# Gate units of the merge moved ahead of its barrier, branch results and weights loaded in other pieces

### What does this kernel compute?

```python
h = rmsnorm(x, norm_pre)                       # per core: 2048 x 1024
proj = einsum('bld,de->ble', h, w_in)          # z_ssd, xbc, dt, q, k, v, z_sb, gates
y = gated_group_rmsnorm(ssd_scan(...), z_ssd, ssd_norm, 2)
y_ssd = einsum('ble,ed->bld', y, w_ssd_proj)
o = stick_breaking(q, k, v)                    # 16 heads of 64
y_sb = einsum('ble,ed->bld', o * silu(z_sb), w_sb_proj)
g_ssd, g_sb = split(sigmoid(gates + b_gate))
merged = g_ssd * y_ssd + g_sb * y_sb
return x + rmsnorm(einsum('bld,de->ble', merged, w_out), norm_post)
```

### What does the change do?

Six things change. (1) Eight of the 32 z_sb units (quarters 2 and 3 of the first four feature groups) are computed during the last head pair, as filler work, and parked raw in f32 in SBUF that is free by then. (2) Four more are computed by TensorE between the point at which the fence's list is taken and its wait. (3) Branch results come back by quarters instead of whole head pairs first; branch weights by 128 columns instead of 512; the gate weights of d = 0 are requested after the fifth of the merge's SiLUs. (4) SiLU results go to 20 buffers instead of 2, and the multiplications of quarters 2 and 3, and the last two each of 0 and 1, are placed in d = 0. (5) At the first fence two value units run after its list is taken. (6) The statistics of the second input tile are placed after the first tile's scaling, and one empty step is dropped from the last SSD step list.

```diff
+    zunits = [(j, g) for g in (2, 3) for j in range(4)]
+    def zsb_raw():
+        for u, (j, g) in enumerate(zunits):
+            ...
+            for c in range(8):
+                K.op("pe", ... matmul(ps[bank][:], lhsT=wt[:, c, j * 128:j * 128 + 128], rhs=hT[:, c, g * 512:(g + 1) * 512], ...))
+                if c < 7:
+                    yield 512
+            K.op("dve", lambda e, ap=ap, bank=bank: e.tensor_copy(out=ap, in_=ps[bank][:]), r=[B_ps[bank]], w=bufs)
+            yield 512
 def bg_step(cur, budget):
         bg_credit[0] += budget
         while bg_credit[0] > 0:
             k_ = len(done)
+            if k_ == len(bg_order) and cur == 7 and pre_w:
+                n_ = next(zgen, None)
+                ...
+                bg_credit[0] -= n_
+                continue
...
-    a_stats(1)
...
-        if 0 <= t + 2 < NT and t >= 0:
+        if t + 2 < NT:
             a_stats(t + 2)
...
-    K.fence()
+    last = K.fence_list()
+    need(("v", 0, 4))
+    K.fence_wait(last)
...
-                    ex_ = ex_ + [[(ev_of[NT - 1],)]]
+                    ex_ = ex_[1:] + [[(ev_of[NT - 1],)]]
...
-        if not pre_w and len(done) == len(bg_order):
+        if "zsb0" not in pre_w and len(done) >= len(bg_order) - 16 and not (len(done) == len(bg_order) - 16 and bg_mid[0]):
             pre_w["zsb0"] = load_w([(C_ZSB, 512)])
+        if "zsb1" not in pre_w and len(done) == len(bg_order):
             pre_w["zsb1"] = load_w([(C_ZSB + 512, 512)])
...
-    K.fence()
+    for _ in zgen:
+        pass
+    last = K.fence_list()
+    zrest = [(0, j, g) for g in (0, 1) for j in range(4)] + [(1, j, g) for g in range(4) for j in range(4)]
+    ...
+    for _ in range(4):
+        zsb_mm()
+    K.fence_wait(last)
...
-    for hp in range(8):
-        K.dma("sp", ogG[:, :, hp, :], og_dr[hp]...)
     for g in range(4):
+        K.dma("sp", ogG[:, g, :, :], og_dr...[:, :, g * 512:(g + 1) * 512], ...)
         K.dma("sp", ynT[:, 4 * g:4 * g + 4, :], ...)
-    for hf in range(2):
-        cs_ = slice(hf * 512, (hf + 1) * 512)
-        K.dma("pool", wA[:, :, cs_], wssd_v[:, :, cs_], w=[B_wA[hf]])
-        K.dma("pool", wB[:, :, cs_], wsb_v[:, :, cs_], w=[B_wB[hf]])
+    def load_ab(d):
+        if d < 8:
+            cs_ = slice(d * 128, (d + 1) * 128)
+            K.dma("pool", wA[:, :, cs_], wssd_v[:, :, cs_], w=[B_wA[d]])
+            K.dma("pool", wB[:, :, cs_], wsb_v[:, :, cs_], w=[B_wB[d]])
+    load_ab(0)
...
+    for n in range(len(zrest)):
+        i2, j, g = zrest[n]
+        zsb_silu(ps[n % 4][:], [B_ps[n % 4]], 4 * i2 + j, g)
+        if zdone[0] < len(zrest):
+            zsb_mm()
+        if n == 4:
+            wt0 = load_w([(C_G, 128), (C_G + 1024, 128)])
+        for g_ in (0, 1):
+            while len(gq[g_]) > 2:
+                zsb_gate(g_)
+        if n >= 8 and nraw < 8:
+            ...
+            zsb_silu(ap, bufs + B_mg, j, g)
+    load_ab(1)
...
     for d in range(8):
-        wt, bw = load_w([(C_G + d * 128, 128), (C_G + 1024 + d * 128, 128)])
+        wt, bw = load_w([(C_G + d * 128, 128), (C_G + 1024 + d * 128, 128)]) if d else wt0
+        load_ab(d + 2)
...
         for g in range(4):
+            while d == 0 and gq[g]:
+                zsb_gate(g)
```

More of the change, by code:

```diff
@@ L127, in fence, with fence_list @@
     def fence(self):
+        self.fence_wait(self.fence_list())
+    def fence_list(self):
         last = []
@@ L134, in fence, with fence_wait @@
         last += [o for o in self.dlast if o is not None]
+        return last
+    def fence_wait(self, last):
         for n in self.ENG:
@@ L329, in build @@
     m0 = mark()
-    dkeep = sb("dkeep", [128, 2, NT, 16])
-    exa = sb("exa", [128, 3, NT, 16])
     B_exa = Buf()
@@ L334, in build @@
     B_dx = Buf()
-    qT = [sb("qT%d" % i, [128, L], BF16) for i in range(2)]
+    qT, kT, vtok = [], [], []
+    for i in range(2):
+        qT.append(sb("qT%d" % i, [128, L], BF16))
+        kT.append(sb("kT%d" % i, [128, L], BF16))
+        vtok.append(sb("vtok%d" % i, [128, NT, 256], BF16))
+    dkeep = sb("dkeep", [128, 2, NT, 16])
+    exa = sb("exa", [128, 3, NT, 16])
     B_q = [[Buf() for _ in range(4)] for _ in range(2)]
-    kT = [sb("kT%d" % i, [128, L], BF16) for i in range(2)]
     B_k = [[Buf() for _ in range(4)] for _ in range(2)]
-    vtok = [sb("vtok%d" % i, [128, NT, 256], BF16) for i in range(2)]
     B_v = [[Buf() for _ in range(NT)] for _ in range(2)]
@@ L430, in bg_one @@
         return n_
+    zraw = [(qT[0][:, 1024 * a:1024 * a + 1024].bitcast(F32), B_q[0][2 * a:2 * a + 2]) for a in range(2)]
+    zraw += [(kT[0][:, 1024 * a:1024 * a + 1024].bitcast(F32), B_k[0][2 * a:2 * a + 2]) for a in range(2)]
+    zraw += [(vtok[0][:, 4 * a:4 * a + 4, :].bitcast(F32).rearrange("p a b -> p (a b)"), B_v[0][4 * a:4 * a + 4]) for a in range(4)]
+    zunits = [(j, g) for g in (2, 3) for j in range(4)]
+    def zsb_raw():
+        for u, (j, g) in enumerate(zunits):
+            wt, bw = pre_w["zsb0"]
+            ap, bufs = zraw[u]
+            bank = aux()
+            for c in range(8):
+                K.op("pe", lambda e, c=c, j=j, g=g, bank=bank, wt=wt: e.matmul(
+                    ps[bank][:], lhsT=wt[:, c, j * 128:j * 128 + 128], rhs=hT[:, c, g * 512:(g + 1) * 512],
+                    start=(c == 0), stop=(c == 7)), r=list(bw) + hT_bufs(g), w=[B_ps[bank]])
+                if c < 7:
+                    yield 512
+            K.op("dve", lambda e, ap=ap, bank=bank: e.tensor_copy(out=ap, in_=ps[bank][:]), r=[B_ps[bank]], w=bufs)
+            aux_done(bank)
+            yield 512
+    zgen = zsb_raw()
     def bg_step(cur, budget):
@@ L435, in bg_step @@
             k_ = len(done)
+            if k_ == len(bg_order) and cur == 7 and pre_w:
+                n_ = next(zgen, None)
+                if n_ is None:
+                    bg_credit[0] = 0
+                    return
+                bg_credit[0] -= n_
+                continue
             if not (bg_mid[0] or (k_ < len(bg_order) and bg_order[k_] < cur + 2)):
@@ L1205, in build, with zsb_mm @@
         run_micro(queue.pop(0))
-    K.fence()
+    for _ in zgen:
+        pass
+    last = K.fence_list()
+    zrest = [(0, j, g) for g in (0, 1) for j in range(4)] + [(1, j, g) for g in range(4) for j in range(4)]
+    zdone = [0]
+    def zsb_mm():
+        i2, j, g = zrest[zdone[0]]
+        wt, bw = pre_w["zsb%d" % i2]
+        bank = zdone[0] % 4
+        zdone[0] += 1
+        proj_feat(wt, bw, j * 128, g, bank)
+    for _ in range(4):
+        zsb_mm()
+    K.fence_wait(last)
     release(m0)
@@ L1217, in build @@
     B_og = [[[Buf() for _ in range(4)] for _ in range(2)] for _ in range(8)]
-    B_wA = [Buf(), Buf()]
-    B_wB = [Buf(), Buf()]
+    B_wA = [Buf() for _ in range(8)]
+    B_wB = [Buf() for _ in range(8)]
     wssd_v = wssd_d.rearrange("(c p) e -> p c e", p=128)
@@ L1222, in build @@
     wout_v = wout_d.rearrange("(c p) e -> p c e", p=128)
-    for hp in range(8):
-        K.dma("sp", ogG[:, :, hp, :], og_dr[hp].rearrange("p (g l) -> p g l", g=4), r=B_ogd[hp], w=[B_og[hp][a][Q] for a in range(2) for Q in range(4)])
     for g in range(4):
+        K.dma("sp", ogG[:, g, :, :], og_dr.rearrange("h p l -> p h l")[:, :, g * 512:(g + 1) * 512],
+              r=[B_ogd[hp][g] for hp in range(8)], w=[B_og[hp][a][g] for hp in range(8) for a in range(2)])
         K.dma("sp", ynT[:, 4 * g:4 * g + 4, :], yn_dr.rearrange("t p f -> p t f")[:, 4 * g:4 * g + 4, :],
@@ new lines, in build, with zsb_silu, zsb_gate @@
+    load_ab(0)
+    NSZ = 20
+    szt = [sb("szt%d" % i, [128, 512], BF16)[:] for i in range(4)]
+    szt += [mergedT[:, 4 + i // 4, (i % 4) * 512:(i % 4) * 512 + 512] for i in range(16)]
+    B_szt = [Buf() for _ in range(NSZ)]
+    szfree = list(range(NSZ))
+    gq = [[], [], [], []]
+    def zsb_silu(ap, r, hp, g):
+        k_ = szfree.pop(0)
+        K.op("act", lambda e: e.activation(out=szt[k_], in_=ap, func=AF.Silu), r=r, w=[B_szt[k_]])
+        gq[g].append((k_, hp))
+    def zsb_gate(g):
+        k_, hp = gq[g].pop(0)
+        ogb_ = [B_og[hp][0][g], B_og[hp][1][g]]
+        K.op("dve", lambda e: e.tensor_tensor(out=ogG[:, g, hp, :], in0=ogG[:, g, hp, :], in1=szt[k_], op=ALU.mult),
+             r=ogb_ + [B_szt[k_]], w=ogb_)
+        szfree.append(k_)
@@ new lines, in build @@
+    nraw = 0
+    wt0 = None
+    for n in range(len(zrest)):
[9 more added lines that the diff above has]
+        if n >= 8 and nraw < 8:
+            j, g = zunits[nraw]
+            ap, bufs = zraw[nraw]
+            nraw += 1
+            zsb_silu(ap, bufs + B_mg, j, g)
@@ L1269, in build @@
     for d in range(8):
-        wt, bw = load_w([(C_G + d * 128, 128), (C_G + 1024 + d * 128, 128)])
+        wt, bw = load_w([(C_G + d * 128, 128), (C_G + 1024 + d * 128, 128)]) if d else wt0
+        load_ab(d + 2)
         if d == 5:
-            K.dma("pool", wA[:, :, 0:512], wout_v[:, :, 0:512], w=[B_wA[0]])
-            K.dma("pool", wB[:, :, 0:512], wout_v[:, :, 512:1024], w=[B_wB[0]])
```

(8 more changed lines are left out.)

### What did one profiled run look like?

One profiled execution on the slowest core, in us unless ns is written; L12 is line 12 of the kernel. 1 busy time (PEld: TensorE's weight loads), 2 busy tenths in 40 slices (PEclk: granted clock), 3 DMA queues, 4 the chain that ended last, 5 costly groups with the idle time before them and its releaser, 6 DMA issues.

```text
span 1349.9 us, 22896 instructions; the slowest of 8 cores (1338.3 to 1349.9 us)
## 1 busy us (share of the span) xinstructions
PE 1246.0 (92%) x7113; PEld 517.9 (38%) x7236; DVE 827.2 (61%) x1389; ACT 854.3 (63%) x1078; POOL 106.7 (8%) x188
## 2 busy tenths in 40 slices
PE   2899999999999999999999999988779899999997
PEld 1444544333334333344333334333224344444443
DVE  2359874776786787687679668866622132333356
ACT  3627762898888889888888988887843212122232
POOL 2300010001000101000000000010010000100023
PEclk9999998999999999999999999998689899999999
DMA  9745564413131213223112120152039711261363
GB/s 233 147 81 94 95 126 118 102 38 85 32 85 38 60 57 54 69 52 60 59 36 66 38 69 32 54 100 52 13 67 209 162 17 16 21 90 16 117 227 156
DMA packets 119956, 109.35 MB, mean 81 GB/s; under 512 B 68256, under 2 KB 100384, under 8 KB 119840
## 3 DMA queue, kind: packets, MB, share of 16 engines
q1 hardware_dynamic: 67680, 83.51, 20.0%
q0 software_dynamic: 52160, 24.38, 15.8%
HBM read 103.81 MB, written 28.44 MB: 98 GB/s over the span
## 4 chain that ended last, share of the span: by engine, by line
PE 69%; ACT 14%; issue 7%; DMA 5%; DVE 3%; POOL 1%; ACTq 0%; DVEq 0%; POOLq 0%; SPq 0%
PE ps L311 16%; PE ps L1067 10%; ACT spF L1107 8%; PE ps L1055 8%; PE ps L1073 7%; PE ps L1128 5%; PE ps L1310 4%; PE ps L1279 4%; PE ps L1284 4%; PE ps L396 4%; PE ps L317 3%; ACT spD L1107 3%; DMA wst<-w_in 3%; PE ps L377 2%; DMA wz<-w_in 2%
## 5 line engine op out<-in xcount | busy, mean ns | idle before, releaser
L1107 ACT ACTIVATE wtb<-ps 128x1024 bf16<-128x1024 f32 (+2 forms) x320 | 283.5, 895 | 105.0 <-PE ps L1055 75.6
L311 PE MATMUL ps<-hT,wst 128*128 128x512 bf16 x1125 | 259.5, 384 | 13.0 <-DMA yn_feat<-ynst 6.6
L1055 PE MATMUL ps<-qT,kT 64*128 64x512 bf16 (+3 forms) x1280 | 211.8, 360 | 34.2 <-ACT spF L1107 13.0
L1107 ACT ACTIVATE spF<-ps 128x1024 bf16<-128x1024 f32 x192 | 182.6, 1029 | 2.8 <-PE ps L1055 2.4
L311 PEld LDWEIGHTS ps<-hT,wst 128*128 128x128 bf16 x1152 | 113.6, 99 | 149.7 <-issue 20.2
L1293 ACT ACTIVATE gs<-ps,bgate 128x512 f32<-128x512 f32 x64 | 44.0, 687 | 172.5 <-PE ps L311 142.3
L396 PE MATMUL ps<-hT,wst 128*128 128x512 bf16 x496 | 151.2, 383 | 1.0 <-issue 0.3
L1073 PE MATMUL ps<-Ssum,cb 128*128 128x512 bf16 (+1 forms) x511 | 142.7, 361 | 0.1
L1296 DVE TENSOR_TENSOR tt<-ps,gs 128x512 f32<-128x512 f32 x64 | 44.3, 692 | 159.5 <-ACT gs L1293 159.5
L1055 PEld LDWEIGHTS ps<-qT,kT 64*128 64x128 bf16 x1280 | 56.1, 93 | 192.3 <-issue 187.8
L1092 DVE TENSOR_TENSOR Ssum<-Ssum,spF 128x1024 bf16<-128x1024 bf16 x168 | 115.5, 688 | 11.0 <-DVE Ssum L1092 5.6
(11 more groups left out here) (124 smaller groups left out, 1489.6 us busy)
## 6 DMA issues: line engine op xcount, KB each, us to landing
seg<-cs_rows SPq DMA_DIRECT2D x32, 512.0 KB, 3.7
wst<-w_in POOLq DMA_DIRECT2D x32, 256.0 KB, 5.4
wst<-w_in POOLq DMA_DIRECT2D x5, 1024.0 KB, 13.2
region<-x SPq DMA_DIRECT2D x8, 512.0 KB, 14.1
xmore<-x SPq DMA_DIRECT2D x8, 512.0 KB, 14.6
sz_rows<-zst SPq DMA_DIRECT2D x32, 128.0 KB, 4.0
xs_rows<-xst SPq DMA_DIRECT2D x16, 256.0 KB, 3.2
xsc<-xs_rows SPq DMA_DIRECT2D x16, 256.0 KB, 3.1
```

Of the source, the lines that this page charges most:

```text
L311: K.op("pe", lambda e, c=c: e.matmul(ps[bank][:], lhsT=wt[:, c, coff:coff + 128], rhs=hT[:, c, g * 512:(g + 1) * 512], start=(c == 0), sto ...
L1055: K.op("pe", lambda e, a_=a_, pr=pr: e.matmul(ps[b0 + a_][:, q0:512], lhsT=kT[par][pr, c * 128:(c + 1) * 128], rhs=qT[par][pr, qs:qs + nq] ...
L1107: K.op("act", lambda e: e.activation(out=dst, in_=psall[:, b0:b0 + 2, q0:512], func=fn), r=[B_ps[b0], B_ps[b0 + 1]], w=[bd])
```

### How fast was the old version?

| | before |
|---|---|
| median of runs | 1351.39 us (lowest 1350.38) |
| profiled execution | 1351.43 us, span of its slowest core 1349.9 us |
| spans of the eight cores | 1338.3 to 1349.9 us, granted clock 0.976 to 0.982 |
| PE busy | 1246.0 us (92%) |
| ACT, DVE busy | 854.3 us (63%), 827.2 us (61%) |
| first unit of the merge starts | 1000.81 us |
| unit of the merge, start to start (1078.84 to 1080.56) | 1.72 us |
| first 15 matmuls of the merge | 4.53 us |
| 16 gate matmuls after the wait for weights, and later ones | 6.39 us, 3.62 us |
| ACT table load, SiLU of one unit | 1.28 us, 0.60 us |
| PEclk from 952 to 970 us | 0.53 |

### What happened to the run time?

Change in run time: -1.2%.

The changed kernel takes 1334.6 us (1334.24 to 1335.38), against 1351.39 us before; the ratio is 0.9884 with a 95% interval of 0.9867 to 0.9902, which is 15.7 us. The ratio is that of the fast executions alone, since in some executions, two of the five of the kernel before among them, some cores show a lower granted clock and take longer. Measured again on another chip it is 0.9894 (0.9876 to 0.9912). The profiled execution has 1334.6 us and a slowest core of 1332.8 us.

What follows compares the result with a forecast made beforehand. TensorE was taken to set the time where the change acts; savings of 26.3 us less 10.4 us of stalls and 1 us of clock gave net minus 15 us, 1336 us, 8 times in 10 between 1327 and 1345 us.

Steps and rivals of the forecast that it cites:

- three waits of TensorE: Waits of 6.6 us at the merge's barrier, 4.5 us for the first gate weights and 2.9 us at the first barrier.
- barrier of the merge: Four gate units, 6.9 us, run ahead of TensorE's wait: minus 5.0 us, and minus 1.2 us for the half-speed restart.
- eight units, net: Eight units, 13.8 us, move into the last head pair, 3.5 us of them in full exponential phases: minus 10.3 us.
- gate weights: At the merge, weights are fetched during the units: minus 4.5 us, and minus 2.8 us for their own restart.
- first barrier and what comes ahead of the last pair: The first barrier, whose wait cost 2.9 us, gives about 2.5 us; the order of the first statistics changes little.
- given back in d = 0: Multiplications queue behind VectorE's addition: TensorE stalls 4.3 us in two quarters, 1.8 us before the second; 1 us for clock.
- full exponential phases: Last head pair: TensorE is busy 13.45 of 14 us there; some 16 of the 64 matmuls fall there, 3.5 us.
- a bank that ScalarE frees only behind the barrier: At the merge's barrier the fifth unit waits for a table load of 1.28 us and SiLU of 0.6 us: 1.6 us stay.
- The step that failed: At the merge's barrier, the last head pair was taken to end in a TensorE wait of 6.6 us.

### Why was the prediction right?

The forecast was 1336 us, 15 us faster, and the kernel took 1334.6 us, 16.8 us below the median of before and 15.7 us by the ratio. Its construction held: three waits of TensorE go, eight units get nearly free room, and d = 0 of the merge gives some of it back. The main cause of the outcome is the eight z_sb units (13.8 us of TensorE) that moved into the last head pair. With the same units run in one row behind the pair the kernel took 1350.9 us, ratio 1.0026 against 0.9894, so that all of the gain was gone. Next come the barrier and the wait for gate weights, and against them stands VectorE's queue.

That the sum came out so close is in part luck. Each of its terms was off by 1 to 3 us, and the errors cancel (measured in the mean of the eight cores, two profiled executions):

| term | forecast | measured |
|---|---|---|
| barrier of the merge | -6.2 us | -7.5 us |
| eight units, net | -10.3 us | -13.5 us |
| gate weights | -7.3 us | -4.5 us |
| first barrier and what comes ahead of the last pair | -2.5 us | -0.9 us |
| given back in d = 0 | +11.4 us | +13.2 us |
| sum | -14.9 us | -13.2 us |

**The units in the last pair.** The prediction charged 3.5 us for the matmuls that fall into full exponential phases and so counted 10.3 us net. This was the term that was mis-sized on the safe side. Both kernels' last pairs last the same, 97.2 and 97.5 us in the mean of the cores, and with the units taken out the pair lasts 99.7 us. With the filler TensorE's granted clock over the pair is 0.97 and without it 0.81, ScalarE's work is 80.4 us in both, and the first exponential phase takes 29.3 us with it and 30.5 us without it. So what the clock gives back pays for the matmuls; that it is the clock and nothing else fits these numbers, but no run changed the clock alone. The kernel before, without units as well, had 97.2 us at a clock of 0.84; why the pair without units takes 2.5 us more in the changed kernel is open (the dropped SSD step may make some 0.5 us of it: with the units in place and that step alone put back the pair lasted 96.8 us against 97.3 us). The Trainium skill ("TensorE: Matmul & The Clock Gate", the section "HAM oscillation — how this bites in real kernels") describes how waiting between groups of matmuls puts the engine back to half rate; there the waits are for transfers, here for ScalarE, and the 0.97 against 0.81 of these traces agrees with that direction.

**The merge's barrier.** The prediction kept 1.6 us of waiting, for a bank that ScalarE frees only behind the barrier, and counted 6.2 us with the restart. TensorE waited nothing, all 192 matmuls of the 24 units follow one another, and the stretch from the last exponential matmul to d = 0 gave 21.3 us in the mean of the cores, 13.8 us of them the eight units and 7.5 us the barrier. The step that failed took the 6.6 us of the slowest core as the barrier's length. Over the eight cores of the kernel before it was 4.3 to 6.6 us, and in the changed kernel the barrier passes 3.5 to 3.8 us after the last exponential matmul, so the first SiLU is done before the four units are. With the four units put behind the barrier, the four cores with a granted clock of 0.99 took 4.7 us more from that matmul to d = 0, and all eight waited 3.1 to 3.4 us. The scan's last store, put back to its later place alone, changed nothing that could be measured (1333.9 against 1332.8 us): the barrier then passed after 4.5 us, as on five of the eight cores of the kernel before, and the four units still covered it.

**The gate weights.** The prediction counted 7.3 us because they are fetched during the units. On the slowest core of before that was right, in the mean of the cores d = 0 lasted 32.1 us and held only 4.5 us of it, one core having waited 0.8 us. The reason was incomplete, for TensorE comes to d = 0 earlier too. These are the requests in the kernel before and in the changed one, each on its slowest core:

```profile
1030.63 1.75 POOL L162 DMA_DIRECT2D wst<-w_in  x2 [26.25 <-PE ps L311]
```

```profile
1006.29 1.75 POOL L168 DMA_DIRECT2D wst<-w_in  x2 [9.34 <-PE ps L317]
```

Before, TensorE was ready for the weights at 1061.15 us, 30.5 us after the request; in the changed kernel it is at 1036.37 us, 30.1 us after it. So the earlier request only keeps step. What took the wait away is that the weights land sooner after their request, at most 22.5 us against 34.1 us (21.5 to 25.3 us against 30.3 to 35.9 us over the eight cores). One pair of 128-column pieces of the branch weights now stands ahead of them in their queue, where four pieces of 512 columns stood, and the branch results come in another order; no run separates the two. With all branch weights requested at the barrier TensorE waited 34.1 us and the kernel took 1370.6 us, but there the requests for the gate weights themselves were held back to 44 and 53 us after the barrier, so that this run does not show the cost of the bytes alone.

**The first barrier and the first tile.** The prediction gave 2.5 us to two value units run ahead of that barrier's wait. Up to the last head pair only 0.9 us is left in the mean of the cores. The 2.9 us wait is gone, but the two value units that fill it take about 3.5 us of TensorE themselves (32 of 96 matmuls that take 10.64 us), so the first softplus phase starts 0.7 us later. That phase went from 20.2 to 18.2 us, with TensorE's granted clock at 1.00 where it was 0.85 behind the wait, and the exponential phase behind it from 29.9 to 30.6 us. The first matmul of the kernel came 2.7 us earlier than before, which the new order of the statistics may explain, but nothing of this shows at the first softplus in the mean of the cores. No run separates these two parts.

**What d = 0 gives back.** The prediction had 4.3 us in each of two quarters, 1.8 us in one, and 1 us for the clock, 11.4 us. Measured are 3.6, 3.6 and 1.6 us of waiting, and in the mean of the cores 13.2 us beyond 27.6 us. The waits were sized well (8.8 us against 10.4 us) and the clock too low (4.4 us against 1 us): on the slowest core the projection behind a 3.59 us wait took 3.57 us instead of 1.89 us, and the gate projections behind it 4.7 and 4.8 us instead of 3.6 us. With all leftover multiplications queued ahead of the first quarter d = 0 lasted 27.6 us on all cores and the kernel took 1320.0 us, ratio 0.9793. So this loss lay in the order of one queue alone, and the change left some 13 us behind.

**Slowest core.** The mean of the cores fell by 13.2 us and the slowest one by 17.1 us in the two traces. The kernel before spread over 11.6 us, mostly by how long a core waited for its gate weights, while after it the cores lie within 5.5 us. A forecast made from the slowest core's rows includes that.

### What carries over to other kernels?

Filler for TensorE in a stage that another engine bounds can cost less than its own time, because it also keeps the clock: compare the granted clock of the stage with and without it. When work is put off to the place where it is needed, look at what stands ahead of it in that engine's queue; multiplications of 0.4 us each cost 13 us in all only because they stood behind the previous quarter's result. For a small load behind large ones read two times from the trace, when its request goes out and how long it then takes to land. In the changed kernel the request came 24 us earlier, yet only as much as its user did, and the landing took 12 us less; with sixteen pieces requested ahead of it the request itself was held back by the limit on open requests. And add up a forecast term by term against the runs: here a sum that was right to 2 us had terms that were off by up to 3 us.

### What did the runs show of the hardware?

A wait of 3.59 us of TensorE was followed by half speed on some cores and by full speed on others, and on two cores by full speed the first time and half speed for a part the second time. In the same trace of the changed kernel the slowest core took 13.4 us for such a quarter, and another core, with the same wait, 10.7 us. This is that other core; its eight matmuls behind the wait take 1.89 us:

```profile
1054.31 1.89 PE L1365 MATMUL ps<-ogG,wB 128*128 128x512 bf16 x8 [3.59 <-DVE ogG L1305]
1056.04 3.62 PE L317 MATMUL ps<-hT,wst 128*128 128x512 bf16 x16
1059.49 1.89 PE L1360 MATMUL ps<-ynT,wA 128*128 128x512 bf16 x8
```

The 1.62 us wait ahead of it was followed by full speed on both.

The second finding is of transfers. In the run that requested all branch weights at once, the branch results had landed some 45 us after the barrier, and from then on only the pieces of 128 columns were moved (512 bytes a row in DRAM, packets of 256 bytes). The DMA engines were busy throughout and moved 104 to 136 GB/s. Where the kernel before loads the output weights in pieces of 512 columns, again alone in the same queue, they moved 195 to 233 GB/s. The first view is 994 to 1072 us of the run with the small pieces, the second 1186 to 1206 us of the kernel before (GB/s in 40 slices of the stretch; there the load runs out from the sixteenth slice on):

```profile
GB/s 54 266 200 152 275 260 257 253 260 215 239 264 256 271 283 255 183 222 276 290 301 242 185 127 130 135 131 136 128 118 127 125 131 119 123 104 106 53 22 9
```

```profile
GB/s 207 209 233 195 203 199 211 203 211 205 205 213 205 205 213 174 129 90 37 12 0 0 0 0 0 0 0 0 0 0 0 0 0 0 0 0 0 0 0 32
```

Two single pieces of 128 columns, alone at 1205 to 1210 us of the kernel before, moved 159 to 181 GB/s, so the size of the piece explains a part of the difference and the rest is open.
